# The key and value block loaded in its turn with the caches behind it, and the queries rotated between the query tiles and hyena's inverse

**Profiler page.** One profiled execution on the slowest core, in us unless ns is written; L12 is line 12 of the kernel. 1 busy time (PEld: TensorE's weight loads), 2 busy tenths in 40 slices (PEclk: granted clock), 3 DMA queues, 4 the chain that ended last, 5 costly groups with the idle time before them and its releaser, 6 DMA issues.

```text
span 2872.9 us, 38425 instructions
## 1 busy us (share of the span) xinstructions
PE 2677.4 (93%) x16721; PEld 2303.0 (80%) x16721; DVE 1235.5 (43%) x1974; ACT 795.2 (28%) x1230; POOL 257.0 (9%) x174
## 2 busy tenths in 40 slices
PE   6999897899999899999989998978999998999998
PEld 5846445579999799999977564465899988999997
DVE  4495644642333422322356846537422333223234
ACT  5121121342224422121352211215322244221212
POOL 0020412000111000000001204210001110000000
PEclk8999999899999999999999999998999999999999
DMA  7131101223322132323201310012332221222220
GB/s 242 46 111 44 30 15 46 76 74 111 103 81 89 33 96 81 117 89 103 78 30 45 104 52 15 15 46 83 99 114 74 89 74 41 78 72 83 67 89 37
DMA packets 214621, 213.40 MB, mean 74 GB/s; under 512 B 29480, under 2 KB 205040, under 8 KB 214070
## 3 DMA queue, kind: packets, MB, share of 16 engines
q1 hardware_dynamic: 214454, 210.95, 23.5%
HBM read 207.52 MB, written 3.41 MB: 73 GB/s over the span
## 4 chain that ended last, share of the span: by engine, by line
PE 82%; DVE 10%; ACT 4%; issue 2%; DMA 1%; SPq 1%; POOL 1%; DVEq 0%; ACTq 0%
PE ps L622 53%; PE ps L581 8%; PE ps L1117 3%; PE ps L605 3%; PE ps L593 3%; DVE arena L1623 2%; PE ps L882 1%; PE ps L672 1%; DVE arena L1720 1%; DMA weights<-in_w_in_dram 1%; ACT normed L723 1%; PE ps L1010 1%; DVE normed L748 1%; PE ps L1266 1%; PE ps L1182 1%
## 5 line engine op out<-in xcount | busy, mean ns | idle before, releaser
L622 PE MATMUL ps<-arena_parts,weights_parts 128*128 128x320 f32 x8160 | 1383.1, 310 | 29.5 <-DVE normed_parts L1696 29.5
L622 PEld LDWEIGHTS ps<-arena_parts,weights_parts 128*128 128x128 f32 x8160 | 1238.0, 187 | 45.1 <-DVE normed_parts L1696 30.2
L539 DVE TENSOR_TENSOR weights_parts<-weights,weights_parts 128x2048 fp32r<-128x2048 f32 (+3 forms) x136 | 276.4, 2032 | 809.4 <-ACT weights_parts L531 809.4
L622 PE MATMUL ps<-normed_parts,weights_parts 128*128 128x320 f32 x2112 | 482.0, 310 | 0.0
L622 PEld LDWEIGHTS ps<-normed_parts,weights_parts 128*128 128x128 f32 x2112 | 355.7, 189 | 0.0
L531 ACT CAST weights_parts<-weights 128x2048 fp32r<-128x2048 f32 (+3 forms) x136 | 225.2, 1656 | 297.4 <-PE ps L622 172.9
L581 PE MATMUL ps<-normed,weights 128*128 128x320 f32 x1024 | 284.3, 437 | 6.2 <-DVE arena L1606 5.5
L581 PEld LDWEIGHTS ps<-normed,weights 128*128 128x128 f32 x1024 | 194.8, 192 | 98.7 <-issue 22.2
L605 PE MATMUL ps<-arena_parts 128*128 128x320 f32 x448 | 106.0, 342 | 52.9 <-DVE arena_parts L755 21.6
L605 PEld LDWEIGHTS ps<-arena_parts 128*128 128x128 f32 x448 | 82.2, 211 | 61.5 <-DVE arena_parts L755 29.6
L593 PE MATMUL ps<-arena_parts,weights_parts 128*128 128x320 f32 x768 | 122.8, 315 | 1.9 <-DVE arena_parts L1829 1.9
(11 more groups left out here) (272 smaller groups left out, 2566.1 us busy)
## 6 DMA issues: line engine op xcount, KB each, us to landing
weights<-in_w_in_dram SPq DMA_DIRECT2D x48, 1024.0 KB, 5.4
weights<-in_ada_w_dram SPq DMA_DIRECT2D x40, 1024.0 KB, 5.4
weights<-in_ffn_w_gate_dram SPq DMA_DIRECT2D x22, 1024.0 KB, 5.4
weights<-in_ffn_w_up_dram SPq DMA_DIRECT2D x22, 1024.0 KB, 5.4
weights<-in_ffn_w_down_dram SPq DMA_DIRECT2D x24, 768.0 KB, 4.6
weights<-in_w_out_dram SPq DMA_DIRECT2D x8, 1024.0 KB, 5.1
weights<-in_w_in_dram SPq DMA_DIRECT2D x66, 64.0 KB, 2.1
arena<-in_ada_w_dram SPq DMA_DIRECT2D x2, 2048.0 KB, 15.6
```

The source lines that it names most:

```text
L539: Vc(dve.tensor_tensor(part_view(m, 1), raw_view(n), part_view(m, 0).bitcast(F32), ALU.subtract) .then_inc(vector_done, 1), "part", m)
L622: m = pe.matmul(tokens(s)[0:cols, lo:hi], a[:, k, oc], x[k][:, lo:hi], start=k == 0 and i == 0, stop=k == n - 1 and i == 2)
```

**Starting point.**

- median of 3 runs: 2873.28 us (2873.16 to 2875.72)
- the profiled execution: 2874.66 us, its span 2872.9 us
- PE busy: 2677.4 us, 93% of the span
- DVE, ACT, POOL busy: 1235.5 us (43%), 795.2 us (28%), 257.0 us (9%)
- chain that ended last: PE 82%, DVE 10%, ACT 4%, issue 2%, DMA 1%
- mean granted clock of PE: 0.968 of full speed

**Task.**

```python
proj = u @ p['w_in']
hy_in, s_z, s_xbc, s_dt, a_q, a_k, a_v, g = jnp.split(proj, SPLIT_IDX, axis=-1)
hy_y = hyena_branch(hy_in, p)                    # x2 * long_conv(x1 * long_conv(v)), convolutions by FFT
ssm_y, ssm_state = ssm_branch(s_z, s_xbc, s_dt, p, h0)
...
cos, sin = axial_rope_tables(L)                  # latent tokens only
q = apply_rope(q, cos, sin)
k = apply_rope(k, cos, sin)
att = latent_attention(q, k, v, ctx[0], ctx[1], sink)   # ctx: cached keys and values
```

**Modification.** Four things move, in both layers; no instruction is added or taken away.

One rotation product is left there, and it stands ahead of the transposes of the values (x5). The scratch of the rotation, `rot_tmp`, moves in the arena to a place that the attention's `S_sb` uses later. The diff, with the moved code cut to its core:

```diff
-    rot_tmp = [arena[:, 8320 + 512 * i:8320 + 512 * (i + 1)] for i in range(2)]
+    rot_tmp = [arena[:, 13824 + 512 * i:13824 + 512 * (i + 1)] for i in range(2)]
@@ tensor
+                def turned_pairs(o):
+                    s = take(pe, "V", "rot", o)
+                    pe.wait_ge(scalar_done, Sc["q", o])
+                    src = qT[o] if o < 4 else kT
+                    Tn(pe.matmul(slot(s)[:, 0:512], K("rotate"), src[:, LP:T], start=True, stop=True)
+                       .then_inc(tensor_done, 1), "rot", o)
                 for o in range(1, 4):
                     q_projection(o)
+                for o in range(3):
+                    turned_pairs(o)
                 product_ready(1)
                 for o in range(4):
+                    if o == 1:
+                        turned_pairs(3)
                     s = take(pe, "V", "hyY", o)
...
                 w_used("kv")
+                turned_pairs(4)
                 s = take(pe, "S", "v")
...
-                for o in range(5):
-                    s = take(pe, "V", "rot", o)
...
@@ vector
                 spectrum(1)
+                def rope(o):
...
+                for o in range(3):
+                    rope(o)
                 split_lo(dve, split_index("kv"))
                 dve.wait_ge(vector_done, Vc.count)
                 for o in range(4):
+                    if o == 1:
+                        rope(3)
                     dve.wait_ge(tensor_done, Tn["hyY", o])
...
-                for o in range(5):
+                rope(4)
@@ sync
-                    elif name == ("kv",):
+                    elif name == ("ada", IN_ATTENTION[1]) and l == key[0]:
                         sp.wait_ge(tensor_done, Tn["hyY", 3])
                         sp.dma_start(kc_rows, A["cache_k"][0, l].rearrange("s g n -> s (g n)")).then_inc(cache_in, 16)
                         sp.dma_start(v_ctx, A["cache_v"][0, l].rearrange("s g n -> s (g n)")).then_inc(cache_in, 16)
```

More of the change, by code:

```diff
@@ L1682, in _ @@
                 spectrum(1)
+                def rope(o):
+                    x = (qT[o] if o < 4 else kT)[:, LP:T]
+                    dve.wait_ge(tensor_done, Tn["rot", o])
+                    if o >= 2:
+                        dve.wait_ge(vector_done, Vc["rope", o - 2])
+                    Vc(dve.tensor_tensor(rot_tmp[o % 2], slot(used("rot", o))[:, 0:512], K("sin"), ALU.mult)
+                       .then_inc(vector_done, 1), "rot", o)
+                    Vc(dve.tensor_tensor(x, x, K("cos"), ALU.mult).then_inc(vector_done, 1))
+                    dve.wait_ge(vector_done, Vc.count)
+                    Vc(dve.tensor_tensor(x, x, rot_tmp[o % 2], ALU.add).then_inc(vector_done, 1), "rope", o)
+                for o in range(3):
+                    rope(o)
                 split_lo(dve, split_index("kv"))
```

**Forecast.** Bound per layer by a serial path: load, cast, split, multiplies, low half, product, five rotations, scores. Terms 9.3 + 1.9 + 9.1 + 2.0 = 22.3 per layer, 44.6 for two, giving 2829 us against the median 2873.28; range 2821 to 2841.

**Outcome.** Change in run time: -1.6%.

The changed kernel takes 2829.6 us (median of 4 runs, 2829.08 to 2830.13) where the kernel before, on the same chip, takes 2874.5 (4 runs): a ratio of 0.984, 95% interval 0.983 to 0.986. The forecast was 2829, 2821 to 2841, faster. The profiled execution took 2829.62 us, its span 2827.8; before it was 2874.66 and 2872.9.

What follows compares the result with a forecast made beforehand.

Steps and rivals of the forecast that it cites:

- Part 1: Key/value load issued in its turn, landing near 458 instead of waiting for hyena's inverse; the queue moves cost nothing.
- Part 2: Four rotations before or inside hyena's inverse: it ends 3.6 us later; new wait for the fourth tile's slot costs nothing.
- Part 3: Key/value product: wait about 1.8 us instead of 14.7, start 9.3 earlier; 1.9 more if the clock stays up.
- the second grade: The 1.8 us pause lowers the clock before the product too: 18.4 us per layer, 2836; half of 32%.
- Part 4: From the product's end to the first scores: 3.2 us instead of 12.3, 9.1 less; TensorE itself late next.
- Part 5: First attention units: clock at full speed at the scores, 2.0 us less per layer.
- the sum: All terms together: 22.3 us per layer, 44.6 for two layers, giving 2829 against the median.
- the upper bound: First attention units: 3.5 us per layer, both stretches at full clock with the column products too.
- the first grade: Only the first attention units run at the lower clock: 20.3 us per layer, 2833; half of 32%.
- the clock rival: The clock is down anyway, in the first attention units or before the product too: 2833 or 2836; 32%.
- The rotations did not hold the inverse: Rival: VectorE slower than reckoned, fourth inverse tile waits beyond 5.5 us of delay; 2836 at twice the durations; 5%.
- The slower rival: Load not early, so the split blocks the fourth inverse tile's slot; decides from a landing near 498.3; 2887 at 505; 2%.

Runs made afterwards that it cites:

- The load alone: Kernel before with only the key/value load moved to its early turn, all five rotations left behind the product: 2843.3 us, ratio 0.989.
- the fourfold low part: Changed kernel with the key/value block's low part made four times instead of once, ahead of the first hyena pair: 2831.7 us, ratio 0.984.
- the rotations alone: Changed kernel with the key/value load in its old place and its low part behind the hyena multiplies: 2851.1 us, ratio 0.991.

**Why the prediction was right, step by step.**

**Part 1, the load costs nothing: right.** Issue near 453, read 453.75; landing 5.2 later; cast at 471.57; no idle ahead of the split. The load alone shows that it brings all of the product's gain by itself.

**Part 2, four rotations: right.** 3.6 us reckoned, 3.44 measured in both layers. The new wait does not show. With its 1.2 us of later start taken off, TensorE came to the fourth inverse tile at 484.7 (I had 484.9) and the slot came free at 479.7 (I had 479.4): 5.0 of slack, which the fourfold low part confirmed.

**Part 3, the product: right.** The wait is 1.80 (I had 1.8), the start 9.5 earlier (9.3). The product takes 14.37 (14.1), 1.6 less instead of 1.9. That the shorter pause left the clock up held in every one of the profiles in which this pause is 1.8 us; with 11.4 the product took 16.0. But the reason that I gave, that 1.8 lies under two pauses of 2.8, is not safe: 1.86 was once enough, in the fourfold low part. I would now put the chance that the clock falls there higher than the share of it that I gave to the second grade.

**Part 4, behind the product: right.** 2.97 instead of 3.2, 9.3 less instead of 9.1. One word was wrong: what is late there is not TensorE but, by a hair, VectorE. TensorE's timeline:

```profile
507.91 1.07 PE L882 MATMUL ps<-weights,cond 128*32 128x256 f32 x16
509.12 0.49 PE L1247 MATMUL ps<-arena,act 64*128 64x128 f32 x4
```

It ends the modulation rows at 508.98, and the last rotation ends at 509.07; the chain goes by the rotation.

**Part 5, the clock in attention: 1.0 to 1.1 instead of 2.0.** This is the term of the sum that was mis-sized. From the first scores to the end of the second modulation product it took 12.04 before (528.28 to 540.32) and takes 10.00 now (509.12 to 519.12). That these 2.04 equal the whole forecast of 2.0 is luck: the working had 1.2 to 1.5 for such a stretch, the modulation product and one or two scores, and counted the column product (L898) only in the upper bound. It lies on the path too, 0.40 shorter (0.94 and 0.54 from its start to the next):

```profile
529.01 1.01 PE L898 MATMUL ps<-const,mod_rows 128*128 128x2 f32 x4
...
540.32 0.81 PE L1243 MATMUL ps<-arena,act 64*128 64x128 f32 x4
```

```profile
509.54 0.61 PE L898 MATMUL ps<-const,mod_rows 128*128 128x2 f32 x4
```

As I had said, the clock falls after the first stretch (timeline and windows):

```profile
515.23 0.44 PE L1261 MATMUL ps<-const,arena 128*128 128x128 f32 x2 [0.87 <-DVE arena L1753]
...
517.26 1.93 PE L882 MATMUL ps<-weights,cond 128*32 128x256 f32 x16
519.12 0.81 PE L1250 MATMUL ps<-arena,act 64*128 64x128 f32 x4
```

```profile
516.00:518.00 2.00, 2.00 (x16) 1.32 (x16) 1.19 (x7) 1.23 (x6) 0.00 (x0) 0.50 0.21 70
...
524.00:526.00 2.00, 2.00 (x14) 1.26 (x12) 1.86 (x10) 0.82 (x4) 0.00 (x0) 0.53 0.00 0
```

It is down for 10 us (515.6 to 525.9), where it was down for 17 (527.5 to 544.5). But 0.9 of the 2.04 was given back some 55 us later. At unit 16 TensorE waits 4.61 in both kernels and starts at half clock in both. Before, the clock came back for the scores:

```profile
596.19 1.54 PE L1254 MATMUL ps<-const,arena 128*128 128x128 f32 x6 [4.61 <-DVE arena L1738]
...
599.40 0.50 PE L1243 MATMUL ps<-arena 64*128 64x128 f32 x4
```

and after, with the same instructions behind the same pause, it came back later:

```profile
575.03 1.54 PE L1261 MATMUL ps<-const,arena 128*128 128x128 f32 x6 [4.61 <-DVE arena L1753]
...
578.41 0.81 PE L1250 MATMUL ps<-arena 64*128 64x128 f32 x4
```

From this pause to the gates it is 11.78 before (596.19 to 607.97) and 12.68 after (575.03 to 587.71). In between it is 0.04 longer. The sum of the three pieces is 2.04 - 0.04 - 0.90 = 1.1; in layer 1 the whole is 1.0. The prediction had looked for the clock only in the first units. My upper bound, 3.5 with both stretches at full clock, was about right: held there by fillers, the units take 3.8 to 3.9 less than before.

**The sum.** Reckoned 22.3 a layer; measured 21.5 and 21.3, as 9.5 + 1.6 + 9.3 + 1.1. Where I was 0.8 to 1.0 a layer too high, the rest of the kernel gave about as much back by chance. 0.9 of it can be named: the pause of 2.8 us in layer 1 after which the clock was down before, and the group took 11.74, left it up this time (before, then after):

```profile
1808.46 11.74 PE L581 MATMUL ps<-normed,weights 128*128 128x320 f32 x32 [2.78 <-DVE arena L1606]
```

```profile
1786.89 8.85 PE L581 MATMUL ps<-normed,weights 128*128 128x320 f32 x32 [2.78 <-DVE arena L1613]
```

From this group to the next it takes 41.28 instead of 42.20. The median of 2829.6 against a forecast of 2829 is therefore closer than its parts deserve; the allowance of 4 us on either side is about the scatter of the rest of the program, 2593.1 to 2597.0.

**The rivals.** The clock was not down before the product, and in the first units only in the second stretch, as the forecast had it. Even so the first grade of the clock rival was half right: 21.3 to 21.5 a layer lies midway between its 20.3 and the forecast's 22.3, and only the stages tell this, not the total. The rotations did not hold the inverse; with three more low parts they did, from 5.0 us of delay on. The slower rival's mechanism exists, but its price was 2.9 us a layer too low, so it would have decided some 3 us of landing time earlier than at 498.3. The load was nowhere near.

**What to carry to other kernels.**

Look what stands first in an engine's queue and waits: here one load behind a guard that it did not need, and one split in front of work that could have gone on, made a serial path of six steps. Reckon each part of a change with the other already in place: the kernel with the rotations alone also won 3.3 us a layer by the place of the low part, which is worth nothing once the load is early. And price a wait of TensorE together with the matmuls behind it; where the wait can't be taken away, superfluous matmuls in it were worth 5 to 7 us a place (both layers), where they needed nothing that comes free late and ended before the wait did.

**What the runs showed of the hardware.**

Whether a pause lowers the granted clock does not follow from its length alone. One of 1.86 us lowered it in layer 0 and one of the same length ahead of the same tile did not in layer 1; a pause of 2.78 ahead of the same group of L581 lowered it in layer 1 of before and not in layer 1 of after. Behind the same pause of 4.61, with the same matmuls, the clock came back later in one kernel than in the other, which cost 0.9 us. What else decides it these runs do not show; such differences, 0.9 us there and 1.7 between the two layers of the fourfold low part, limit how close a forecast can come here.

Matmuls of constants hold the clock: it was 1.00 through the first attention units and the `z1` tile, where without them it was 0.50 from 515.6 to 525.9 and over the first three pairs of the tile (356 to 362). They cost time of their own where they started late and outlasted the wait, at unit 16.
